# Attention scores by pairs of heads in two row halves of TensorE

**Trace summary.** The page is one execution under the profiler, slowest core; times in us unless marked ns, Lnnn a source line. Parts: engine busy times, 40 slices in busy tenths (PEclk is TensorE's granted clock), DMA queues, the critical chain, the costliest instruction groups (busy, mean ns, idle before and its releaser), DMA issues.

```text
span 1320.2 us, 15461 instructions
## 1 busy us (share of the span) xinstructions
PE 1225.4 (93%) x5832; PEld 983.5 (75%) x5832; DVE 918.6 (70%) x1026; ACT 598.8 (45%) x680; POOL 44.9 (3%) x88
## 2 busy tenths in 40 slices
PE   4787979899999999999998999889999999999997
PEld 2565737676788888588885886778888888888885
DVE  3679848776766663344445477667889889889996
ACT  3431216751422221122214445665776767667761
POOL 0010100000000000000000000000000000000000
PEclk9797989889999999999999899899999999999998
DMA  8553630034355554144351341075989989989980
GB/s 348 197 176 112 207 112 1 1 118 137 128 191 191 193 204 162 63 143 144 141 177 46 96 151 42 1 295 197 346 331 346 369 305 348 370 301 359 363 304 35
DMA packets 98999, 255.83 MB, mean 194 GB/s; under 512 B 6718, under 2 KB 56054, under 8 KB 97782
## 3 DMA queue, kind: packets, MB, share of 16 engines
q1 hardware_dynamic: 86080, 212.90, 45.0%
q0 software_dynamic: 11520, 41.95, 9.2%
q10 hardware_dynamic: 1334, 0.13, 0.1%
HBM read 253.90 MB, written 1.05 MB: 193 GB/s over the span
## 4 chain that ended last, share of the span: by engine, by line
PE 73%; DVE 14%; DMA 5%; ACT 4%; issue 3%; ACTq 0%; SPq 0%; DVEq 0%
PE ps L306 20%; PE ps L307 20%; PE ps L308 20%; DMA ada<-in_w_ada_dram 3%; DVE acc_mix L387 2%; DVE wl L279 2%; PE ps L706 2%; PE ps L678 2%; PE ps L413 2%; DVE rstd L636 2%; DMA raw<-in_w_in_dram 2%; DVE tmp L555 1%; PE ps L534 1%; DVE xl L560 1%; PE ps L1150 1%
## 5 line engine op out<-in xcount | busy, mean ns | idle before, releaser
L306 PE MATMUL ps<-xh,wh 128*128 128x512 f32 (+1 forms) x768 | 292.5, 381 | 34.8 <-DVE wl L279 20.1
L1134 DVE TENSOR_TENSOR mwl<-mraw,mwh 128x2816 fp32r<-128x2816 f32 (+1 forms) x96 | 294.6, 3087 | 33.6 <-ACT mwh L1127 33.5
L307 PE MATMUL ps<-xl,wh 128*128 128x512 f32 (+1 forms) x768 | 285.5, 372 | 0.0
L308 PE MATMUL ps<-xh,wl 128*128 128x512 f32 (+1 forms) x768 | 285.1, 371 | 0.0
L1127 ACT ACTIVATE mwh<-mraw 128x2816 fp32r<-128x2816 f32 (+1 forms) x96 | 245.9, 2561 | 73.3 <-PE ps L308 72.4
L279 DVE TENSOR_TENSOR wl<-raw,wh 128x2048 fp32r<-128x2048 f32 x59 | 135.1, 2291 | 147.4 <-ACT wh L273 147.3
L306 PEld LDWEIGHTS ps<-xh,wh 128*128 128x128 f32 x768 | 150.4, 196 | 68.2 <-issue 34.0
L307 PEld LDWEIGHTS ps<-xl,wh 128*128 128x128 f32 x768 | 150.7, 196 | 23.9 <-issue 1.2
L308 PEld LDWEIGHTS ps<-xh,wl 128*128 128x128 f32 x768 | 150.4, 196 | 23.8
L273 ACT ACTIVATE wh<-raw 128x2048 fp32r<-128x2048 f32 x59 | 112.6, 1908 | 111.2 <-PE ps L308 98.3
L306 PE MATMUL ps<-mwh,xg_h 128*128 128x512 f32 (+1 forms) x384 | 145.0, 378 | 2.1 <-DVE hg L1377 1.6
(11 more groups left out here) (221 smaller groups left out, 1591.5 us busy)
## 6 DMA issues: line engine op xcount, KB each, us to landing
mraw<-in_moe_w_dram SPq DMA_DIRECT2D x128, 704.0 KB, 6.4
ada<-in_w_ada_dram POOLq DMA_DIRECT2D x80, 512.0 KB, 4.7
raw<-in_ffn_w_dram SPq DMA_DIRECT2D x33, 1024.0 KB, 5.3
mraw<-in_moe_w_dram SPq DMA_DIRECT2D x24, 1024.0 KB, 6.2
mraw<-in_moe_w_dram SPq DMA_DIRECT2D x40, 512.0 KB, 7.3
raw<-in_w_in_dram SPq DMA_DIRECT2D x18, 1024.0 KB, 5.3
raw<-in_w_out_dram SPq DMA_DIRECT2D x8, 1024.0 KB, 5.7
ada_a<-in_w_ada_dram SPq DMA_DIRECT2D x4, 1024.0 KB, 8.2
```

What stands on the lines that cost most here:

```text
L306: pe.matmul(out_ap, lh, rh, start=first, stop=False)
L307: pe.matmul(out_ap, lh, rl, start=False, stop=False)
L308: return pe.matmul(out_ap, ll, rh, start=False, stop=last)
L1134: dve.tensor_tensor(mwl[:, m_slot(c), 0:n], mraw[:, m_slot(c), 0:n], mwh[:, c % 3, 0:n], ALU.subtract).then_inc(sem("mlo"), 1)
```

**Starting point.**

- time, median of 3: 1322.93 us (1322.51 to 1324.33)
- the profiled execution: 1321.93 us, span 1320.2 us
- TensorE matmul (PE) busy: 1225.4 us (93%)
- VectorE (DVE) busy: 918.6 us (70%)
- ScalarE (ACT) busy: 598.8 us (45%)
- first and last score product of both layers (L678) start: 195.1 and 837.7 us

**Computes.**

```python
s_win = jnp.einsum('bnqgrd,bnkgd->bngrqk', qb, kb) * scale
s_win = jnp.where(valid[None, :, None, None], s_win, -jnp.inf)
s_ctx = jnp.einsum('bnqgrd,blgd->bngrql', qb, kcf) * scale
m = jnp.maximum(jnp.maximum(s_win.max(-1, keepdims=True), s_ctx.max(-1, keepdims=True)), sk)
p_win = jnp.exp(s_win - m)
p_ctx = jnp.exp(s_ctx - m)
denom = jnp.exp(sk - m) + p_win.sum(-1, keepdims=True) + p_ctx.sum(-1, keepdims=True)
o = (jnp.einsum('bngrqk,bnkgd->bnqgrd', p_win, vb)
     + jnp.einsum('bngrql,blgd->bnqgrd', p_ctx, vcf))
o = o / jnp.moveaxis(denom, 4, 2)
```

**Change tried.** The scores of two heads are made together, each by a product over 64 of the 128 rows, into the two score banks; both exponentials of the pair before must have ended. Transposes follow one pair behind and values two pairs behind. The keys are held in both halves (`kd` has half of its former tiles, and two products and copies per layer instead of four). The norms at the end of the attention come two turns later. The semaphores of the two layers are merged and count on.

```diff
-                for i in range(4):
+                for i in range(2):
                     pe.matmul(ps[:, 4 + i, :], const[:, C_DUP + i * P:C_DUP + (i + 1) * P], z[:, 16, :],
                               start=True, stop=True).then_inc(sem("kd_ps"), 1)
...
             for u in range(len(us) + AFTER):
-                if u < len(us):
-                    hd, b = us[u]
+                if u < len(us) and u % 2 == 0:
+                    b = us[u][1]
                     k0, k1 = unit_keys(b)
                     if u >= 2:
-                        pe.wait_ge(sem(f"p{layer}"), u - 1)
-                    s = ps[:, u % 2, 0:(k1 - k0) * P]
-                    last = pe.matmul(s, z[:, 12 + hd // 2, b * P:(b + 1) * P],
-                                     kd[:, hd // (HEADS // N_KV), hd % 2, k0 * P:k1 * P], start=True, stop=True)
+                        pe.wait_ge(sem("p"), NU * layer + u)
+                    for r in range(2):
+                        hd, rows = us[u + r][0], slice(r * HD, (r + 1) * HD)
+                        last = pe.matmul(ps[:, r, 0:(k1 - k0) * P], z[rows, 12 + hd // 2, b * P:(b + 1) * P],
+                                         kd[rows, hd // (HEADS // N_KV), k0 * P:k1 * P], start=True, stop=True)
+                        if b >= 2:
+                            last.then_inc(sem("s"), 1)
                     if b < 2:
                         m = P * (1 - b)
-                        last = pe.matmul(ps[:, u % 2, m:m + P], ident_b[:, :], mask_b[:, b, :], start=False,
-                                         stop=True, skip_group_check=True)
-                    last.then_inc(sem(f"s{layer}"), 1)
-                if 1 <= u <= len(us):
-                    v = u - 1
+                        for r in range(2):
+                            pe.matmul(ps[:, r, m:m + P], ident_b[:, :], mask_b[:, b, :], start=False, stop=True,
+                                      skip_group_check=True).then_inc(sem("s"), 1)
+                for v in (u - 2, u - 1):
+                    if u % 2 or not 0 <= v < len(us):
+                        continue
...
-                if 2 <= u < len(us) + 2:
-                    v = u - 2
+                for v in (u - 4, u - 3):
+                    if u % 2 or not 0 <= v < len(us):
+                        continue
...
-                own_norms_pe(pe, layer, u)
+                own_norms_pe(pe, layer, u - 2)
...
-                if 1 <= u < len(us) + 1 and u % 2:
-                    pt_copy(act, layer, u - 1, lambda o, i: act.activation(o, i, ACT.Copy))
-                if 2 <= u < len(us) + 2:
-                    v = u - 2
+                if 2 <= u < len(us) + 2 and u % 2 == 0:
+                    pt_copy(act, layer, u - 2, lambda o, i: act.activation(o, i, ACT.Copy))
+                if 4 <= u < len(us) + 4:
+                    v = u - 4
...
-                    if v % 2:
-                        pt_copy(dve, layer, v, dve.tensor_copy)
                     dve.wait_ge(sem("den"), NU * layer + v + 1)
                     dve.reciprocal(rden[:, v:v + 1], rden[:, v:v + 1]).then_inc(sem("rden"), 1)
+                if 3 <= u < len(us) + 2 and u % 2:
+                    pt_copy(dve, layer, u - 2, dve.tensor_copy)
                 if u == 2:
                     mod_out(dve, 4 if layer else 1)
                 for step in range(conv_rate(layer) * u, min(conv_rate(layer) * (u + 1), 5 * CT)):
                     conv_step(dve, layer, step // 5, step % 5)
-                own_norms_dve(dve, layer, u)
+                own_norms_dve(dve, layer, u - 2)
...
-        AFTER = 7
+        AFTER = 9
```

More of the change, by code:

```diff
@@ L62 @@
 C_DUP = C_ROT + P
-C_BONES = C_DUP + 4 * P
+C_BONES = C_DUP + 2 * P
 C_ID = C_BONES + P
@@ L92, in constant_table @@
         for g in range(2):
-            t[HD * g + p % HD, C_DUP + (2 * g + p // HD) * P + p] = 1.0
+            t[HD * g + p % HD, C_DUP + g * P + p] = 1.0
         t[HD * (p // HD):HD * (p // HD + 1), C_BONES + p] = 1.0
@@ L194, in hybrid_backbone @@
         ada0 = [at("ada0_a", ZONE, [P, 4, 2 * D])[0], at("ada0_b", A, [P, 4, 2 * D])[0]]
-        kd, o = at("kd", A, [P, 2, 2, TOK])
+        kd, o = at("kd", A, [P, 2, TOK])
+        o += 2 * TOK * 4
         vtok, o = at("vtok", o, [P, NBLK, P])
@@ L592, in qk_act @@
             if c == KD_AT:
-                for i in range(4):
-                    act.wait_ge(sem("kd_ps"), 4 * layer + i + 1)
-                    act.activation(kd[:, i // 2, i % 2, :], ps[:, 4 + i, :], ACT.Copy).then_inc(sem("kd"), 1)
+                for i in range(2):
+                    act.wait_ge(sem("kd_ps"), 2 * layer + i + 1)
+                    act.activation(kd[:, i, :], ps[:, 4 + i, :], ACT.Copy).then_inc(sem("kd"), 1)
         def qk_pe(pe, layer, c):
@@ L616, in qk_pe @@
             if c == VT_AT:
-                pe.wait_ge(sem("kd"), 4 * layer + 3)
+                pe.wait_ge(sem("kd"), 2 * layer + 2)
                 for b in range(NBLK):
@@ L662, in pt_copy @@
             n = (k1 - k0) * P
-            eng.wait_ge(sem(f"pt_ps{layer}"), v + 1)
+            eng.wait_ge(sem("pt_ps"), NU * layer + v + 1)
             if v >= 2:
-                eng.wait_ge(sem(f"o_ps{layer}"), v - 1)
+                eng.wait_ge(sem("o_ps"), NU * layer + v - 1)
             out_of(pt[:, v % 2, 0:n], ps[:, 2 + v % 2, 0:n]).then_inc(pt_sem(layer, v), 1)
@@ L669, in att_pe @@
             us = units(layer)
-            pe.wait_ge(sem("kd"), 4 * layer + 4)
+            pe.wait_ge(sem("kd"), 2 * layer + 2)
             for u in range(len(us) + AFTER):
-                if u < len(us):
-                    hd, b = us[u]
+                if u < len(us) and u % 2 == 0:
+                    b = us[u][1]
                     k0, k1 = unit_keys(b)
                     if u >= 2:
-                        pe.wait_ge(sem(f"p{layer}"), u - 1)
-                    s = ps[:, u % 2, 0:(k1 - k0) * P]
-                    last = pe.matmul(s, z[:, 12 + hd // 2, b * P:(b + 1) * P],
-                                     kd[:, hd // (HEADS // N_KV), hd % 2, k0 * P:k1 * P], start=True, stop=True)
+                        pe.wait_ge(sem("p"), NU * layer + u)
[5 more added lines that the diff above has]
+                            last.then_inc(sem("s"), 1)
                     if b < 2:
                         m = P * (1 - b)
-                        last = pe.matmul(ps[:, u % 2, m:m + P], ident_b[:, :], mask_b[:, b, :], start=False,
-                                         stop=True, skip_group_check=True)
-                    last.then_inc(sem(f"s{layer}"), 1)
-                if 1 <= u <= len(us):
-                    v = u - 1
+                        for r in range(2):
[4 more added lines that the diff above has]
+                        continue
                     k0, k1 = unit_keys(us[v][1])
-                    pe.wait_ge(sem(f"p{layer}"), v + 1)
+                    pe.wait_ge(sem("p"), NU * layer + v + 1)
                     if v >= 2:
@@ L693, in att_pe @@
                                             ident)
-                    last.then_inc(sem(f"pt_ps{layer}"), 1)
-                if 2 <= u < len(us) + 2:
-                    v = u - 2
+                    last.then_inc(sem("pt_ps"), 1)
+                for v in (u - 4, u - 3):
+                    if u % 2 or not 0 <= v < len(us):
+                        continue
                     hd, b = us[v]
@@ L703, in att_pe @@
                     if v >= 2:
-                        pe.wait_ge(sem(f"o{layer}"), v - 1)
+                        pe.wait_ge(sem("o"), NU * layer + v - 1)
                     for i in range(k1 - k0):
@@ L707, in att_pe @@
                                          vtok[:, k0 + i, g * HD:(g + 1) * HD], start=i == 0, stop=i == k1 - k0 - 1)
-                    last.then_inc(sem(f"o_ps{layer}"), 1)
+                    last.then_inc(sem("o_ps"), 1)
                 if u == 2:
                     mod_cols(pe, 4 if layer else 1)
-                own_norms_pe(pe, layer, u)
+                own_norms_pe(pe, layer, u - 2)
         def att_act(act, layer):
@@ L721, in att_act @@
                     if u >= 2:
-                        act.wait_ge(sem(f"pt_ps{layer}"), u - 1)
+                        act.wait_ge(sem("pt_ps"), NU * layer + u - 1)
                     act.activation(pm[:, u % 2, 0:n], ps[:, u % 2, 0:n], ACT.Exp, bias=negm[:, u:u + 1], scale=SCALE,
-                                   accum_out=rsum[:, u:u + 1]).then_inc(sem(f"p{layer}"), 1)
+                                   accum_out=rsum[:, u:u + 1]).then_inc(sem("p"), 1)
                     i = layer * HEADS + hd
@@ L727, in att_act @@
                                    scale=-1.0).then_inc(sem("es"), 1)
-                if 1 <= u < len(us) + 1 and u % 2:
-                    pt_copy(act, layer, u - 1, lambda o, i: act.activation(o, i, ACT.Copy))
-                if 2 <= u < len(us) + 2:
-                    v = u - 2
+                if 2 <= u < len(us) + 2 and u % 2 == 0:
```

(35 more changed lines are left out.)

**Outcome.** The kernel now needs 0.95% more time.

The changed kernel takes 1337.14 us (median of 4, 1334.84 to 1338.70); the kernel before, run beside it, takes 1323.63 us. The ratio is 1.0095, with a 95% interval of 1.0079 to 1.0112: slower by 13.5 us. The profiled execution took 1337.09 us.

What follows compares the result with a forecast made beforehand. TensorE set the pace before; the change closes a loop through VectorE and ScalarE. The sum 4.5 + 1.5 + 4 - 3.4 was taken as about 6 us slower: 1328.5 us, range 1318 to 1337.

Steps and rivals of the forecast that it cites:

- a loop that closes: Scores of a pair now wait for both exponentials of the pair before, with VectorE and ScalarE doing the two units in turn.
- The length of the loop: 512-key pairs: period of 4.95 us with full overlap of the halves, 5.35 us with half, against 4.59 us before.
- The overlap of the halves: Score products: two halves at work together take up to 0.91 us out of each pair of 512 keys.
- The clock: TensorE: a further risk outside the sum; where it was busy 6.60 of 10 us, it was granted 0.79.
- 512-key pairs of layer 0: Eight pairs lose 3 to 6 us, entered as 4.5, with TensorE idle for over 1 us in each.
- Layer 1 at zero: Attention of layer 1: no cost, as first units wait for VectorE anyway and later ones have room for norm products.
- The end of each attention: Later norms and a deeper pipe cost about 2 us at the end of each layer's attention, 4 in the sum.
- The 256-key pairs: Pairs of 256 keys lose about 1.5 us.
- The key products: Two of four key products per layer go: certain gain of 1.7 us per layer, 3.4 us in all.
- The way to a faster kernel: Full overlap, more norms hidden, free tail: 0.5 us a pair over 16 pairs plus key products give 1315 us; faster 0.22.

**Why the prediction was right, and where it was too small.**

The main cause, stated outright: with two banks for the scores, the scores of a pair wait for both exponentials of the pair before. The chain then runs scores, maximum, maximum, exponential, scores, through three engines, and TensorE, which had been the limit, idles in it. With a third bank for the scores, so that they wait for the first exponential only, the kernel takes 1313.44 us instead of 1337.14, with the half-row products, the later norms and the deeper pipeline all still in it. The idle time costs the clock of TensorE as well: filled with products that nobody reads, it gives back 5.4 us.

The direction held: slower was forecast, 1328.5 us, and 1337.14 was measured, just above the upper end of the range of 1318 to 1337. The mechanism, a loop that closes, was right; that the number came within 9 us owes something to a loop that cost less in layer 0 than forecast, while the clock and layer 1, both put at nothing, cost more.

- **The length of the loop: right in the total, by two misses that offset each other.** The prediction put a pair of 512 keys in layer 0 at 4.95 us, if the two halves of a score overlap fully, against 4.59 before. The changed kernel shows 4.87 us on average over four pairs. In the pair from 218.56 us, scores and masks took 1.33 us up to the first maximum, where the forecast had 0.91 and two masks; from there to the next scores it was 3.57 us, where it had 3.9, as TensorE started 0.83 us after the start of the second exponential and not 1.02. Taking both maxima first, which takes one convolution step out of the loop, gave 4.69 us.
- **The overlap of the halves: right for the greater part.** The four passes of two half-row products take 1.13 us in the chain, where full overlap had been put at 0.91 and four passes over full rows in the same order take 1.98 us: 0.85 us less a pair. With full rows, and the two key products more per layer that they need, the kernel took 1349.55 us, 12.4 us more. The Trainium skill says under TensorEngine Tiling (Array Packing), Key Properties, that different tiles can load weights and multiply in parallel; by these passes the trace agrees.
- **The clock: named as a risk and left out of the sum. This term was mis-sized.** In the second and third pair of layer 0 the clock fell to 0.50, and these two pairs took 13.6 us. With products that nobody reads in the idle time, the clock stayed at 1.00 there, the two pairs took 10.4 us, and the kernel took 1331.74 us: 5.4 us of the 13.5 hang on it, about 3 us in each layer. In the same kernel the 512-key pairs of layer 0 took 2.8 us more than before the change; that is the loop alone, where 4.5 had been forecast.
- **Layer 1 at zero: this step failed.** The argument was that its first units wait for VectorE anyway, which runs three convolution steps in each unit there. But VectorE had been busy for 13.23 of the 14.60 us of those units, and in the pair order it has to wait for the next scores, which wait for ScalarE, which waits for VectorE: it is busy for 14.21 of 20.00 us. The first three pairs took 20.0 us instead of 14.6. With the idle time filled and the clock at 1.00 they took 16.9 us: of the 5.4 us lost, 3.1 are the clock and 2.3 the loop. With both maxima first, and the clock at 0.66 for part of the time, they took 15.1 us. That the later units have room was right: the next four pairs took 20.5 us, against 20.6 before.
- **The end of each attention, 2 us a layer: the size was near, the reason not shown.** From the start of the last pair's scores to the projection, layer 0 took 12.2 us where it had taken 9.0, and layer 1 13.7 where it had taken 12.2: 4.7 us against 4 forecast. Of the two reasons given, later norms and deeper pipe, the first cost nothing in the old order: the norms later alone gave 1321.02 us, 1.7 us less than the kernel before. What is the depth of the pipeline, what the loop and what the clock, which is below 1.00 for part of these stretches in both kernels, was not separated.
- **The 256-key pairs, 1.5 us: somewhat small.** From the first to the last of them it was 2.4 us.
- **The key products, "gained for certain" 3.4 us: half of it was there.** In layer 1 the two products left take 1.72 us in the chain, where four took 3.43. In layer 0 the first scores start at 195.66 us, not before the 195.14 of the kernel before: ahead of them TensorE waits for the sums of the modulation on VectorE anyway. The view of waits, 160 to 196 us, of the kernel after (L414 is TensorE's product of the modulation, L388 the sum that it waits for):

```profile
PE ps L414 <- DVE acc_mix L388: 8.3, 1, 8.3
```

That wait was 6.4 us in the kernel before, but 7.7 us with the norms later alone, which has all four key products; so how much of the rise comes from the products saved is not shown. No gain is seen either: the first scores start between 194.3 and 195.7 us in the five profiles with two key products, and between 195.0 and 195.3 in the three with four.

The forecast terms were 4.5 us for the 512-key pairs of layer 0, 1.5 for its 256-key pairs, nothing for layer 1, 4 for the ends, less 3.4. They add up to 6.6 us, which the prediction rounds to 6, and its 1328.5 us lies 5.6 above the 1322.93 of the kernel before. By the profiled executions the terms are 5.9 (3.2 of it the clock, by the kernel with the idle time filled), 2.4, 5.2 and 4.7, less 1.7: 16.5 us, of which 15.2 arrive in the span. The largest part of what was missing is the clock in both layers (6 us by the profiled executions, 5.4 by the medians), then the loop in layer 1 and the key products of layer 0. The way to a faster kernel was added up wrongly too: 0.5 us a pair over 16 pairs and 3.4 us of key products are 11.4 us, which gives 1311.5 us and not 1315.

**What to carry to other kernels.**

Work taken from the engine that sets the pace counts only as long as that engine still sets it: before batching two units, follow the chain from one batch to the next through every engine and count how many buffers allow the next batch to start. Here one more PSUM bank for the batched operand turned a loss of 13.5 us into a gain of 10. Place the idle time that a batch opens as well, above all at the start of a stage, where there is no older work to fill it: its cost can be paid a second time in the clock of TensorE, here 5.4 us.

**What the runs showed of the hardware.**

- In the kernel before the change with products over 64 of 128 rows for its scores, one at a time between full-row products, the granted clock was 0.50 for the whole of 220 to 250 us although TensorE was busy for 30.00 of 30 us. That execution took 1397.68 us and another of the same kernel 1327.67, at mean clocks of 0.911 and 0.966. The Trainium skill, TensorE: Matmul & The Clock Gate, Part 1, says that "the default state is throttled, and activity releases the throttle". This execution differs from a plain reading of that: matmul records without a gap did not release it. Why is open, and so is what differs between the executions. With two half-row products at once and a third bank for the scores, the clock stood at 1.00 from 195 to 250 us.
- The four passes of a pair of half-row products took 1.13 us against 1.98 us over full rows, for the same 512 keys, in float32 and at a granted clock of 1.00.
